# A 24-step compressor contraction, shared products for gates and memory keys, other score banks and a halved last tile

### What does this kernel compute?

```python
# layer 0: 8 forget-gate columns of a wide projection
q, k, v, f_logit, b_gate, c_gate, u = jnp.split(h @ w_in, [i1, i2, i3, i4, i5, i6], axis=-1)
log_f = jax.nn.log_sigmoid((f_logit + b_f).astype(jnp.float32))

# cross attention, two layers: keys from 256 memory rows
k, v = jnp.split(m @ w_kv, 2, axis=-1)

# compressor of the sparse attention: 2 layers, once for keys and once for values
def compress(kv, pos, w1, w2):              # 31 blocks of 32 rows x 96, stride 16, in 2 groups
    chunks = kv.reshape(B, G, S // CMP_STRIDE, CMP_STRIDE, dh)
    blocks = jnp.concatenate([chunks[:, :, :-1], chunks[:, :, 1:]], axis=3)
    flat = (blocks + pos).reshape(B, G, S // CMP_STRIDE - 1, CMP_BLOCK * dh)   # 3072 wide
    return jax.nn.gelu(flat @ w1) @ w2      # w1: 3072 x 96

# the end of the program
x = layer_norm(ALPHA * x + 0.5 * swiglu_2(...), ln3_g, ln3_b)   # written out, 4 tiles of 128 rows
```

### What does the change do?

It has seven parts.

1. The compressor contracts in 24 steps of 128 instead of 32 of 96. The rows of `w1` are reordered on the way in (`packed_rows`), and a fourth quarter of partitions (96 to 127) holds the rows that every fourth step had. VectorE lays the blocks out with ten additions for each operand instead of four; GpSimd's memset of that quarter is gone.
2. The gates' unit has 32 columns. Main part and remainder lie beside each other as 64 stationary columns, so two matmuls for each k give all products (remainder by remainder too), and VectorE adds the two halves.
3. For the memory keys, the main part of the weight is multiplied once with both parts of the memory (512 columns), and the remainder with the main part (256 columns). ScalarE copies one half out, and VectorE adds the other.
4. In cross attention a turn of results that comes behind the last item of the loop uses the score banks.
5. In the sparse attention the output tile done ahead, behind the last items, is tile 1, and tile 3 is in the list after it.
6. Two casts on ScalarE stand ahead of a copy out of PSUM, and one copy for the hidden values stands ahead of a remainder on VectorE.
7. The last tile of the program is multiplied, summed, scaled and stored in two halves of 512 columns.

```diff
+def packed_rows():
+    order = []
+    for j in range(32):
+        if j % 4 < 3:
+            rest = (j // 4 * 4 + 3) * 96 + 32 * (j % 4)
+            order += list(range(96 * j, 96 * j + 96)) + list(range(rest, rest + 32))
+    return np.array(order)
...
-            for j in (0, 16):
-                units.append(((s, "w1", z, j), [w1[j * 96:(j + 16) * 96, :].rearrange("(j p) n -> p j n", p=96)], 96, 16, 96))
+            for j in (0, 12):
+                rows((s, "w1", z, j), w1, j, 12, 0, 96)
...
-    cols(("fox", "f"), win, 1536, 128)
+    cols(("fox", "f"), win, 1536, 32)
...
+        def split_views(n, cut):
+            p, k, w = units[n][2:]
+            if n == U["fox", "f"]:
+                both = WR[:, n % NWR, 0, 0:2 * k * w].rearrange("p (k z n) -> p z k n", k=k, z=2)
+                return both[:, 0], both[:, 1], STG[:, n % NSTG, 0:k * w].rearrange("p (k n) -> p k n", k=k)
+            return WR[0:p, n % NWR, 0, cut], WR[0:p, n % NWR, 1, cut], STG[0:p, n % NSTG, cut]
...
-            for t in range(NT):
+            for t in range(NT - 1):
                 g.wait_ge(*ve.at("f5", "x", t))
                 sp.dma_start(out[0, tcol(t), :], X[:, t, :]).then_inc(stored.sem, stored.up())
+            for i in range(2):
+                c = slice(512 * i, 512 * i + 512)
+                g.wait_ge(*ve.at("f5", "x half", i))
+                sp.dma_start(out[0, tcol(3), c], X[:, 3, c]).then_inc(stored.sem, stored.up())
...
-                        g.wait_ge(*mm.at(before, "group", 2))
-                        po.memset(RB[96:128, 0:3968].bitcast(F32), 0.0).then_inc(pw_zero.sem, pw_zero.up("block_zeros", s))
...
+            def out_halves(s, nk, operand, points, t, group):
+                ws = [take((s, "d", k0)) for k0 in group]
+                for half in range(2):
+                    c = slice(half * 512, half * 512 + 512)
+                    for w, k0 in zip(ws, group):
+                        for j in range(2):
+                            g.wait_ge(*points(k0 + j, t))
+                            lh, ll = operand(k0 + j)
+                            last = mm3(P[:, 2 * t + half, :], lh[:, tcol(t)], ll[:, tcol(t)], w[0][:, j, c], w[1][:, j, c],
+                                       False, k0 + j == nk - 1)
+                    if half == 0:
+                        last.then_inc(mm.sem, mm.up(s, "y half", t))
+                return last
...
-                            turn_result(it["t"])
+                            turn_result(it["t"], sbank if s[0] == "x" and i >= len(items) else None)
...
-                feat(wf, 0, 128, b, ("fox", "f"))
+                both = WR[:, U["fox", "f"] % NWR, 0, 0:NK * 64].rearrange("p (k n) -> p k n", k=NK)
+                for k in range(NK):
+                    for z in range(2):
+                        last = pe.matmul(P[0:64, b, :], both[:, k, :], H4(z, k), start=k == 0 and z == 0,
+                                         stop=k == NK - 1 and z == 1)
...
-                        b = where[s, "k", i] = pick(ALL, (ac, (s, "k", i)))
-                        feat(w, 128 * j, 128, b, (s, "k", i), rhs=mt, n=MEM_L)
+                        b = where[s, "k", i] = pick(ALL, (ve, (s, "k", i)))
+                        both = P[:, b, :].rearrange("p (z n) -> p z n", z=2)
+                        for k in range(NK):
+                            pe.matmul(both, w[0][:, k, 128 * j:128 * j + 128], MT[:, :, k, :], start=k == 0, stop=False)
+                            last = pe.matmul(P[:, b, 0:MEM_L], w[1][:, k, 128 * j:128 * j + 128], MT[:, 0, k, :], start=False,
+                                             stop=k == NK - 1)
+                        last.then_inc(mm.sem, mm.up(s, "k", i))
...
-                    for j0 in (0, 16):
+                    for j0 in (0, 12):
                         w = take((s, "w1", z, j0))
-                        for j in range(16):
+                        for j in range(12):
                             jj = j0 + j
                             last = mm3(P[0:62, b, 0:96], N_BR[:, 0, jj], N_BR[:, 1, jj], w[0][:, j, :], w[1][:, j, :],
-                                       jj == 0, jj == 31)
+                                       jj == 0, jj == 23)
...
-                        out_tile(s, 8, ht_operand, points, 3, 0)
+                        out_tile(s, 8, ht_operand, points, 1, 0)
...
-                out_proj(s, 8, ht_operand, points, [1, last_turn, 2, 0])
+                out_proj(s, 8, ht_operand, points, [3, last_turn, 2, 0])
...
-                        a.copy(X_K[:, i, :], P[:, where[s, "k", i], 0:MEM_L]).then_inc(ac.sem, ac.up(s, "k", i))
+                        a.copy(X_K[:, i, :], P[:, where[s, "k", i], MEM_L:2 * MEM_L]).then_inc(ac.sem, ac.up(s, "k", i))
...
+                after((s, "c", 1))
                 head("c", 2, N_KCHEAD(2), N_KCHEAD(3), "kc")
-                after((s, "c", 1))
...
+                    if i:
+                        after((s, "p"))
                     a.copy(N_U[:, i, 16:528], P[:, where[s, "p", i], :]).then_inc(ac.sem, ac.up(s, "pu", i))
-                after((s, "p"))
...
+            def last_norm(s, t, col, z):
+                half = lambda i: slice(512 * i, 512 * i + 512)
+                sums = [col(0), STAT[:, 16:17]]
+                for i in range(2):
+                    g.wait_ge(*mm.at(s, "y" if i else "y half", t))
+                    v.scalar_tensor_tensor(out=z[:, half(i)], in0=X[:, t, half(i)], scalar=ALPHA, in1=P[:, 2 * t + i, :],
+                                           op0=ALU.mult, op1=ALU.add, accum_out=sums[i]).then_inc(ve.sem, ve.up())
+                g.wait_ge(*ve.now())
+                ts(col(1), sums[0], sums[1], -1.0 / D, ALU.add, ALU.mult, s, "mu", t)
+                g.wait_ge(*ve.now())
+                g.wait_ge(*bc[0].at(s))
+                stt(X[:, t, :], z, col(1), BC[:, 0, :], ALU.add, ALU.mult, s, "xg", t)
+                g.wait_ge(*ac.at(s, "rs", t))
+                g.wait_ge(*ve.at(s, "xg", t))
+                g.wait_ge(*bc[1].at(s))
+                for i in range(2):
+                    stt(X[:, t, half(i)], X[:, t, half(i)], col(2), BC[:, 1, half(i)], ALU.mult, ALU.add, s, "x half", i)
...
-                ts(z8, P[0:8, where["fox", "f"], :], BF[:, 0:1], None, ALU.add, None, "fox", "z")
+                cp(z8, P[32:40, where["fox", "f"], :])
+                g.wait_ge(*ve.now())
+                stt(z8, P[0:8, where["fox", "f"], :], BF[:, 0:1], z8, ALU.add, ALU.add, "fox", "z")
...
                 for c in range(4):
+                    for j in range(2):
+                        i = 2 * c + j
+                        g.wait_ge(*ac.at(s, "k", i))
+                        tt(X_K[:, i, :], X_K[:, i, :], P[:, where[s, "k", i], 0:MEM_L], ALU.add, s, "k", i)
                     after((s, "k", c))
...
-                    for gg in range(2):
-                        src = N_KC[:, z, gg, :].rearrange("p (n y) -> p y n", y=16)
-                        for x in range(2):
-                            tt(bv[:, x, :, gg, :], src[:, :, x:x + 31],
-                               pos[:, x, :].unsqueeze(2).broadcast_to([96, 16, 31]), ALU.add)
+                    for x in range(2):
+                        for gg in range(2):
+                            src = N_KC[:, z, gg, :].rearrange("p (n y i) -> p y i n", y=4, i=4)
+                            tt(bv[0:96, x, :, :, gg, :], src[:, :, 0:3, x:x + 31],
+                               pos[:, x, :, 0:3].unsqueeze(3).broadcast_to([96, 4, 3, 31]), ALU.add)
+                        for i in range(3):
+                            ps = slice(32 * i, 32 * i + 32)
+                            src = N_KC[ps, z, :, :].rearrange("p g (n y i) -> p y i g n", y=4, i=4)
+                            tt(bv[96:128, x, :, i, :, :], src[:, :, 3, :, x:x + 31],
+                               pos[ps, x, :, 3].unsqueeze(2).unsqueeze(3).broadcast_to([32, 4, 2, 31]), ALU.add)
                     ve.name(s, "bv", z)
+                    if z:
+                        hidden(0)
                     g.wait_ge(*ac.at(s, "blk", z))
                     rest(N_BRF[:, 1, :], N_BLK, N_BRF[:, 0, :], s, "blk", z)
...
                 blocks(1)
-                hidden(0)
```

More of the change, by code:

```diff
@@ L308, in build @@
         N_VD = BIG[:, 10496:11264].rearrange("p (g n) -> p g n", g=2)
-        N_BLK = XN[0:96, :, :].rearrange("p a n -> p (a n)")[:, 0:1984]
-        N_BR = RB[:, 0:3968].rearrange("p (s j m) -> p s j m", s=2, j=32)
-        N_BRF = RB[0:96, 0:3968].rearrange("p (s m) -> p s m", s=2)
+        N_BLK = XN[:, :, :].rearrange("p a n -> p (a n)")[:, 0:1488]
+        N_BR = RB[:, 0:2976].rearrange("p (s j m) -> p s j m", s=2, j=24)
+        N_BRF = RB[:, 0:2976].rearrange("p (s m) -> p s m", s=2)
         N_GT = [BC[0:62, 0, 96 * z:96 * z + 96] for z in range(2)]
@@ L467, in finished @@
                         pl.sem, pl.up(s, "on", t, br))
+                g.wait_ge(*pw_zero.at("zeros", s))
                 def diagonal():
@@ L644, in out_groups @@
```

(54 more changed lines are left out.)

### Where does the old version spend its time?

One profiled execution on the slowest core, in us unless ns is written; L12 is line 12 of the kernel. 1 busy time (PEld: TensorE's weight loads), 2 busy tenths in 40 slices (PEclk: granted clock), 3 DMA queues, 4 the chain that ended last, 5 costly groups with the idle time before them and its releaser, 6 DMA issues.

```text
span 3491.9 us, 39480 instructions
## 1 busy us (share of the span) xinstructions
PE 3464.8 (99%) x17465; PEld 2910.7 (83%) x17465; DVE 1423.2 (41%) x1499; ACT 1185.7 (34%) x1744; POOL 140.6 (4%) x119
## 2 busy tenths in 40 slices
PE   9999999999999999999999999999999999999999
PEld 7788888888888888888888888888888888788887
DVE  4543433337735233332335554223422355552333
ACT  3343422236734222232224343222322233532222
POOL 2110000000000000000000120000000000210000
PEclk9999999999999999999999999999999999999999
DMA  5224232223342322233222213322332223023321
GB/s 159 85 73 145 66 115 97 97 79 98 118 141 67 109 97 97 85 109 97 99 98 81 70 31 103 97 97 97 109 97 97 97 68 112 25 73 98 97 100 55
DMA packets 246334, 325.90 MB, mean 93 GB/s; under 512 B 18321, under 2 KB 215489, under 8 KB 246162
## 3 DMA queue, kind: packets, MB, share of 16 engines
q1 hardware_dynamic: 241376, 308.77, 27.3%
q0 software_dynamic: 4784, 14.59, 1.2%
q10 hardware_dynamic: 2, 0.00, 0.0%
HBM read 321.22 MB, written 2.10 MB: 93 GB/s over the span
## 4 chain that ended last, share of the span: by engine, by line
PE 96%; DVE 2%; ACT 1%; DMA 0%; issue 0%; POOL 0%; SPq 0%; DVEq 0%; ACTq 0%
PE P L577 29%; PE P L579 29%; PE P L578 29%; PE P L712 3%; PE P L582 3%; PE P L737 3%; DVE WR L1566 0%; DVE BIG L1574 0%; DVE HT L1574 0%; DVE STAT L1680 0%; PE P L988 0%; ACT WR L1075 0%; PE P L716 0%; PE P L1005 0%; DVE XN L1574 0%; ACT BC L1088 0%
## 5 line engine op out<-in xcount | busy, mean ns | idle before, releaser
L1566 DVE TENSOR_TENSOR WR<-STG,WR 128x2048 fp32r<-128x2048 f32 (+3 forms) x292 | 650.7, 2231 | 1318.1 <-ACT WR L1075 1317.9
L577 PE MATMUL P<-HT,WR 128*128 128x512 f32 (+1 forms) x3016 | 1123.6, 373 | 1.8 <-DVE HT L1574 1.6
L578 PE MATMUL P<-HT,WR 128*128 128x512 f32 (+1 forms) x3016 | 1120.7, 372 | 0.0
L579 PE MATMUL P<-HT,WR 128*128 128x512 f32 (+1 forms) x3016 | 1120.6, 372 | 0.0
L1075 ACT CAST WR<-STG 128x2048 fp32r<-128x2048 f32 (+3 forms) x324 | 562.1, 1736 | 1054.4 <-PE P L579 1054.2
L577 PEld LDWEIGHTS P<-HT,WR 128*128 128x128 f32 x3016 | 569.5, 189 | 100.3 <-DVE HT L1574 2.0
L579 PEld LDWEIGHTS P<-HT,WR 128*128 128x128 f32 x3016 | 569.5, 189 | 97.3
L578 PEld LDWEIGHTS P<-HT,WR 128*128 128x128 f32 x3016 | 569.6, 189 | 97.0
L577 PE MATMUL P<-WR,HT 128*128 128x512 f32 (+1 forms) x1344 | 524.1, 390 | 2.4 <-DVE BIG L1574 1.7
L579 PE MATMUL P<-WR,HT 128*128 128x512 f32 (+1 forms) x1344 | 521.0, 388 | 0.0
L578 PE MATMUL P<-WR,HT 128*128 128x512 f32 (+1 forms) x1344 | 520.6, 387 | 0.0
(11 more groups left out here) (188 smaller groups left out, 2396.9 us busy)
## 6 DMA issues: line engine op xcount, KB each, us to landing
STG<-in_w_ffn_gu_dram SPq DMA_DIRECT2D x44, 1024.0 KB, 5.0
STG<-in_ffn_w_gate_dram SPq DMA_DIRECT2D x44, 1024.0 KB, 5.3
STG<-in_ffn_w_up_dram SPq DMA_DIRECT2D x44, 1024.0 KB, 5.3
STG<-in_ffn_w_down_dram SPq DMA_DIRECT2D x44, 1024.0 KB, 4.9
STG<-in_w_ffn_down_dram SPq DMA_DIRECT2D x22, 1024.0 KB, 4.9
STG<-in_w_xkv_dram SPq DMA_DIRECT2D x16, 1024.0 KB, 5.7
STG<-in_w_in_dram SPq DMA_DIRECT2D x12, 1024.0 KB, 5.3
STG<-in_w_xq_dram SPq DMA_DIRECT2D x8, 1024.0 KB, 5.0
```

Of the source, the lines that this page charges most:

```text
L577: pe.matmul(o, lh, rh, start=first, stop=False)
L578: pe.matmul(o, lh, rl, start=False, stop=False)
L579: return pe.matmul(o, ll, rh, start=False, stop=last)
L1566: v.tensor_tensor(WR[0:p, n % NWR, 1, cut], STG[0:p, n % NSTG, cut], WR[0:p, n % NWR, 0, cut].bitcast(F32), ALU.subtract).then_inc(ve.sem, ...
```

### How long did it take before?

| | before |
|---|---|
| median of three runs | 3492.72 us (3492.49 to 3493.09) |
| profiled execution, its own time | 3493.66 us |
| its span in the trace | 3491.9 us |
| TensorE matmul busy | 3464.8 us (99%), 17465 instructions |
| VectorE busy | 1423.2 us (41%) |
| ScalarE busy | 1185.7 us (34%) |
| GpSimd busy | 140.6 us (4%) |
| mean granted clock of TensorE | 0.999 |
| share of TensorE in the chain that ended last | 96% |
| TensorE's idle time ahead of a transpose, ended by VectorE's remainder in HT | 3.4 us, 4 times, longest 1.0 us |
| all of TensorE's waits in the list of waits | 18.1 us |

### What was predicted before the run?

TensorE was taken as the bound, busy 3464.8 of 3491.9 us. Savings of 5.4 (compressor), 1.8 (gates), 1.7 (keys), 1.2 (tail) and 1.5 us (banks, tile) sum to 11.6 us, giving 3481.1 us, range 3477.5 to 3485.5.

### Did it help?

The kernel needs nearly the same time, 0.32% less.

| | before | after |
|---|---|---|
| median of seven runs | 3493.09 us (3492.49 to 3493.91) | 3481.91 us (3481.30 to 3482.79) |
| span of the profiled execution | 3491.9 us | 3480.8 us |
| TensorE matmul busy, instructions | 3464.8 us, 17465 | 3456.1 us, 17233 |
| VectorE busy | 1423.2 us | 1434.3 us |
| ScalarE busy | 1185.7 us | 1180.1 us |

The ratio is 0.9968 (95% interval 0.9957 to 0.9979): 11.2 us less. (The entries of the list of waits before add up to 18.6 us; the table further up has 18.1.)

What follows compares the result with a forecast made beforehand.

Steps and rivals of the forecast that it cites:

- TensorE's shortened stream: Whole kernel: TensorE bounds it almost everywhere, so what counts is what the change takes from its stream and the tail.
- VectorE's added work lies off the path, the slack ahead of the compressors holds it.: VectorE, 41% busy: six more additions per compressor operand and sixteen for the keys were expected to cost no time.
- The rival that the forecast named: Longer block layout, or keys releasing banks late, makes TensorE wait 5 us at each of four compressors: 3501 us; slower 0.02.
- Compressor: Four compressors: eight steps fewer, times three matmuls each, are 96 matmuls fewer at 0.0565 us, 5.4 us saved.
- Gates: Gates' products: 8 of 24 matmuls of 512 columns go, 0.23 us apart, 1.8 us saved.
- Memory keys: Memory keys: each of 128 steps takes 0.347 us instead of 0.36 us, 1.7 us saved.
- Banks and tile: Transposes waiting 3.4 us for VectorE's remainder, and output-tile waits: 1.5 us back from the other banks and other tile.
- The tail behind the last matmul: End of kernel: half-sized first sum, first store sooner, second store a half-sized transfer, together 1.2 us saved.

### Why was the prediction right, and where a step of it was wrong?

The forecast was 3481.1 us, in a range of 3477.5 to 3485.5 us, with faster by over 0.2% as the likeliest; measured were 3481.91 us against 3493.09 us before, ratio 0.9968 (0.9957 to 0.9979). That the gain comes from TensorE's shortened stream was right. The claim that the other engines' side of it costs nothing was wrong as it was argued, and only a part of the change to which the forecast gave no value, the new order of two casts and one copy, made it come out: with the copy in its old place the time was 3490.84 us, outside the range.

**The main cause.** The compressor's 24 steps take 96 of the matmuls of 96 columns out of TensorE's stream, 0.0565 us each, 5.4 us; the stages from the first compressor matmul to the first score became 2.5 us shorter in each of the two layers. But that gain exists only together with the new order of two casts on ScalarE and one copy on VectorE. With the 24 steps alone, in the old order, the kernel took 3495.69 us, ratio 1.0008 (0.9999 to 1.0017) to the kernel before; with the same matmuls in the new order it took 3486.96 us. And in the changed kernel, with nothing but the copy of the hidden values (the compressor's first product, which TensorE needs for the second) put back behind the remainder on VectorE, it took 3490.84 us instead of 3481.91 us. The other parts of the change (gates, memory keys, score banks, output tile, last tile) give the 5.0 us from 3486.96 to 3481.91 us. The casts were never put back alone; what they are worth is read from waits.

**The step that failed: "VectorE's added work lies off the path, the slack ahead of the compressors holds it."** The slack was looked for at the wrong consumer. The compressors themselves did have it: in the trace before, the second operand was ready 11.4 us ahead of its compressor. But VectorE works in program order, and behind the longer layout (ten additions, 6.6 us, for four, 3.8 us) and the remainder stood a copy of 0.2 us that TensorE already waited for: 0.2 us, in each layer of the kernel before. That wait, small as it was, told that this copy was on the edge. TensorE now comes 1.4 us sooner, and the copy, in its old place, later: a wait of 1.8 us with the compressor alone, of 2.7 us with the copy moved back in the changed kernel. In the same way two casts on ScalarE stood behind copies out of PSUM that wait for TensorE, and with the 24 steps alone TensorE waited 1.5 and 0.7 us per layer for the remainders made from them; in the new order it waits 0.3 us for each. The rival that the forecast named, that the longer layout makes TensorE wait and the time ends on the other side, is what happens without the new order; it named the wait at the compressors, and it lies behind them.

**What the forecast did not have at all: the clock.** Behind the wait of 1.8 us TensorE's granted clock stood at 0.50 for 3.4 us (0.43 us from start to start of a 512-column product, instead of 0.227 us), and behind that of 2.7 us for as long; behind the waits of 1.5 and 0.7 us in the same stages the rows show 1.00. That is 1.6 us more for each of the longer waits, in both layers. The two levels are 1.2 GHz (512 columns in 0.427 us) and 2.4 GHz. This agrees with the Trainium skill, "TensorE: Matmul & The Clock Gate", Part 1, by which the throttled level is the default and activity releases it: the traces here also start at the spacing of 1.2 GHz and leave it some 17 to 20 us into the span. The kernels with these waits also spread more from run to run (3493.66 to 3497.53 us and 3488.72 to 3492.64 us, against 3481.30 to 3482.79 us). A clock that falls in some executions and not in others would do that, but it is not shown: each kernel has one trace, and that of the kernel with the 24 steps alone is one of the slowest executions, 3497.34 us.

**The terms of the sum.**

- Compressor, forecast 5.4 us: the distance was right (0.0566 us after), the stages gave 5.1 us in the two layers together. The waits in them changed too: 0.2 us for the hidden values is gone, two waits of 0.3 us for weights' remainders are new, in each layer. The kernel with compressor and new order alone was 6.0 us faster than the one before.
- Gates, forecast 1.8 us: from the gates' first matmul to the first memory key it was 1.25 us less, in every trace with the new gates against every one with the old. The 16 matmuls that are left of 24 took 3.6 us instead of 5.4 us, but the next product started 0.46 us after the last of them, 0.24 us of it a wait for VectorE.
- Memory keys, forecast 1.7 us: measured 0.6 us, a third. This is the mis-sized term. Three products of 256 columns took 23.20 us for the 64 steps of a layer, one of 512 and one of 256 took 22.9 us. Undisturbed, a step takes 0.353 to 0.355 us instead of the 0.347 us that came from adding distances measured in uniform rows of products; and a remainder that VectorE finishes late holds TensorE up 0.1 us longer than before, as TensorE is there sooner. A difference of 0.013 us between two sums of distances, times 128, was too fine for rows printed to 0.01 us. With another, contiguous operand of 512 columns (which leaves the remainder of the memory out) it took the same 22.9 us, so the two separate stretches of the operand aren't the reason for the longer step; what is, stays open. With the keys alone put back to three products the kernel took 3482.80 us, 0.9 us more.
- Banks and tile, forecast 1.5 us: with these two alone put back the kernel took 3484.46 us, 2.5 us more. The other tile takes away two waits of 0.9 us whole; the stretches with it are 1.1 us shorter each. The other banks take away two waits of 1.0 us, but let a wait of 0.8 us appear each time six matmuls later: by the stretches 0.1 us remains of each.
- The tail behind the last matmul, forecast 1.2 us: 1.0 us. The first sum shrank by 0.53 us as forecast.

Terms too high (keys, gates, tail, together 1.9 us, and the compressor by 0.3 us) stand against one too low (banks and tile, by 1.0 us) and 0.6 us that no term has: 0.3 us of the start, which is not the change's, and a wait of 0.3 us at a transpose near the end that is gone. That the number is so close is in part luck.

### What carries over to other kernels?

When the engine at the limit gets faster, every instruction that feeds it must come sooner by the same amount, and a wait of 0.2 us in the old trace marks the first that will not: look for it, and for what stands ahead of it in its engine's program order, before a gain in the stream is booked. A small copy for the busy engine belongs ahead of large work for later; here the place of one copy of 0.2 us was worth 8.9 us. And a wait can cost more than itself: behind waits of 1.8 and 2.7 us TensorE's granted clock fell to 0.50, which here cost another 1.6 us each time.

### What did the runs show of the hardware?

- A wait of TensorE of 1.8 us in a stream that is otherwise full was followed by a granted clock of 0.50; one of 1.47 us, 13 us ahead of it, by 1.00.
- At the start of every execution TensorE's matmuls lie at the spacing of 1.2 GHz: in the kernel before those of 256 columns start 0.213 us apart up to 19.5 us into the span, and 0.12 us apart from 21.8 us on. The eight traces differ in where it ends (17.1 to 20.2 us), and in the one with the copy moved back the granted clock fell again from 15.4 to 18.8 us, behind a wait of 1.8 us. Where it ends late, the gates' first matmul mostly starts late too: at 83.70 us where it ends at 17.1 us, at 85.36 us where it ends at 20.2 us. The rows of granted clock print 1.00 ahead of its first change, so there the spacing is what tells.
- The distance between the starts of matmuls, each with a stationary load of its own: 0.0565 us at 96 columns, 0.120 us at 256, 0.227 us at 512. Each is the columns at 2.4 GHz (0.040, 0.107, 0.213 us) and some 0.013 to 0.017 us. The Trainium skill, "TensorE: Matmul & The Clock Gate", "Back-to-back issue gap", gives N / 2.4 + 2.5 ns for the isolated gap, 0.216 us at 512 columns, and 131 ns at 512 columns for a stream in which every matmul has its load. This trace shows 0.227 us in such a stream, and the measurement decides.
- An addition over 32 partitions and 248 elements took 0.573 us on VectorE, one over 96 partitions and 372 elements 0.788 us, and in the kernel before one over 96 partitions and 496 elements 1.002 us: 0.21 us for each 124 elements, with 32 partitions as with 96, so fewer partitions bought nothing. In the changed kernel, columns as above (count, busy us, mean ns, idle us before):

```profile
L1627 DVE TENSOR_TENSOR XN<-BIG,POS 32x248 f32<-32x248 f32 x24 | 13.7, 573 | 0.7
L1627 DVE TENSOR_TENSOR XN<-BIG,POS 96x372 f32<-96x372 f32 x16 | 11.9, 788 | 0.1
```
